# Own rows and halo of a hybrid attention block taken from a reordered x

### Which function is being tuned?

```python
xn = rms_norm(x, attn_norm_gain[l])              # x: (1, 256, 2048) float32
z = jnp.einsum('bsd,de->bse', xn, w_in[l])
q, k, v, qi, ki, wi, pu, qm = split_columns(z, IN_SPLITS)
...
a_out = dsa_sparse_attention(q, k, v, qi, ki, wi, pos)   # a query sees chunks of 64 up to its own
p_out = multiscale_pool_mixer(pu, pool_w[l], pool_scale[l])  # windows of 2, 4, 8, 16 tokens back
...
mixed = jnp.concatenate([a_out, p_out, m_out], axis=-1)
x = x + jnp.einsum('bse,ed->bsd', mixed, w_out[l])
hn = rms_norm(x, ffn_norm_gain[l])
x = x + peer_ffn(hn, ...)      # gathers rows of two tables of 16384 x 2048
```

### What was edited?

Each core gets its own x, with the chunks of 64 tokens that its queries may not see put first, the others behind them in their order. The last 128 rows then hold the core's 32 tokens and the 16 ahead of them (where there are any). The tables by row (`rope_k`, `adm`) follow the same order. `x_own` becomes the second block of x, `sel` becomes 128 x 160, the load of 48 rows goes, the separate row scales go, and the scales of the two blocks are made at their place. The second memory block's load no longer waits for the products of the own rows.

```diff
--- before.py
+++ after.py
@@ -45,8 +45,6 @@
 SHARED = (8, 4)
 NOWHERE = 65536.0
 SEL_W = T + J * T
-HALO = max(POOL_WINDOWS)
-OWN = HALO + T
 KI_W = 64 + IDX_HEADS
 ATT_TOPK = 64
 ATT_SCALE = 128.0 ** -0.5
@@ -157,7 +155,7 @@
             return cst[:, FIRST[name]:FIRST[name] + WIDTH[name]]
 
         ident, gain_a, gain_m, adm = const("ident"), const("gain_a"), const("gain_m"), const("adm")
-        sel = const("sel")[0:OWN, :]
+        sel = const("sel")
         rope_k = const("rope_k").rearrange("p (b n f) -> p b n f", b=SB, n=2)
         rope_q = const("rope_q").rearrange("p (n f) -> p n f", n=2)
         rope_ki = rope_k.rearrange("p b n (f e) -> p b n f e", e=2)[:, :, :, :, 0]
@@ -167,16 +165,15 @@
         keys = const("keys").rearrange("p (w n) -> p w n", w=2)
         iota, pool_scale, resid = const("iota"), const("pool_scale"), const("resid")
 
-        x_own, x_junk = mem_rows[0:OWN, 1, :], mem_rows[:, 0, :]
+        x_own, x_junk = x_rows[:, SB - 1, :], mem_rows[:, 0, :]
         mem_junk = tmp[:, :, :].rearrange("p a n -> p (a n)")
 
 
-        sel_r = sb("sel_r", [P, SEL_W])[0:OWN, :]
+        sel_r = sb("sel_r", [P, SEL_W])
         tmask = sb("tmask", [P, T])
         tmask4 = sb("tmask4", [P, J, T])
         rep = spare_b[:, 0:512].rearrange("p (j r t) -> p j r t", j=J, r=J)
         stat = sb("stat", [P, 100])
-        o_ssq, o_var, o_rstd = stat[0:OWN, 96:97], stat[0:OWN, 97:98], stat[0:OWN, 98:99]
         ssq, var, rstd = stat[:, 0:4], stat[:, 4:8], stat[:, 8:12]
         k_ssq, k_rs = stat[:, 12:28], stat[:, 28:44]
         km_ssq, km_rs = stat[:, 44:52], stat[:, 52:60]
@@ -298,8 +295,7 @@
         wki_hi_done, wki_lo_done, xt_hi_done = sem("wki_hi_done"), sem("wki_lo_done"), sem("xt_hi_done")
         xt_psum, xt_evac, own_psum, own_evac = sem("xt_psum"), sem("xt_evac"), sem("own_psum"), sem("own_evac")
         mt_psum, mt_evac = sem("mt_psum"), sem("mt_evac")
-        own_in, wi_psum, wi_evac = sem("own_in"), sem("wi_psum"), sem("wi_evac")
-        o_ssq_done, o_var_done, o_std = sem("o_ssq_done"), sem("o_var_done"), sem("o_std")
+        sel_in, wi_psum, wi_evac = sem("sel_in"), sem("wi_psum"), sem("wi_evac")
         ki_psum, ki_evac, ki_roped, ki_t, kiT_evac = (sem(x) for x in ("ki_psum", "ki_evac", "ki_roped", "ki_t", "kiT_evac"))
         wi_spread = sem("wi_spread")
         own1_evac, qi_roped, qi_t, qiT_evac = sem("own1_evac"), sem("qi_roped"), sem("qi_t"), sem("qiT_evac")
@@ -365,8 +361,7 @@
                 slot_free(sp, n)
                 sp.dma_start(slot(n), a["w"][n]).then_inc(slot_in[SLOT_OF[n]], 16)
                 if n == 0:
-                    sp.dma_start(x_own, a["x_own"]).then_inc(own_in, 16)
-                    sp.dma_start(sel, a["sel"]).then_inc(own_in, 16)
+                    sp.dma_start(sel, a["sel"]).then_inc(sel_in, 16)
                 if n == 2:
                     sp.dma_start(w_ki[:, :, :], a["w_ki"].rearrange("p (k n) -> p k n", k=KT)).then_inc(w_ki_in, 16)
                     sp.dma_start(cst[:, N_LATE:N_SPREAD], a["c_late"]).then_inc(late_in, 16)
@@ -379,10 +374,7 @@
                 if n in (5, 6):
                     b = n - 5
                     if b == 0:
-                        sp.wait_ge(o_ssq_done, 1)
                         sp.wait_ge(ssq_done, SB)
-                    else:
-                        sp.wait_ge(own_psum, 6)
                     sp.dma_start(mem_rows[:, b, :], a["mem"][b * P:(b + 1) * P, :]).then_inc(mem_in[b], 16)
 
             sp.wait_ge(result_done, 1)
@@ -505,7 +497,7 @@
             transpose_x()
             pe.wait_ge(xt_evac, 8)
 
-            pe.wait_ge(own_in, 32)
+            pe.wait_ge(sel_in, 16)
             for j in range(J):
                 ins = mm(bank[4][quad(j), :], sel[:, 0:T], x_own[:, j * C:(j + 1) * C], start=True, stop=True)
             ins.then_inc(resid_psum, 1)
@@ -838,17 +830,12 @@
                               scale=gain_a[:, k0 + i:k0 + i + 1])
                 ins.then_inc(xt_hi_done, 1)
             split_keys_unit(0)
-            act.wait_ge(own_in, 32)
-            run(x_junk[0:OWN, :], x_own, ACT.Square, accum_out=o_ssq).then_inc(o_ssq_done, 1)
-            act.wait_ge(o_var_done, 1)
-            run(o_rstd, o_var, ACT.Sqrt).then_inc(o_std, 1)
+            row_squares(x_rows, x_in, 0, x_junk)
+            row_std(0)
             act.wait_ge(resid_psum, 1)
             run(resid, bank[4], ACT.Copy).then_inc(resid_evac, 1)
-            act.wait_ge(o_ssq_done, 1)
-            row_squares(x_rows, x_in, 0, x_junk)
             act.wait_ge(w_ki_in, 16)
             run(w_ki_split[:, :, 0:64], w_ki[:, :, 0:64], ACT.Copy).then_inc(wki_hi_done, 1)
-            row_std(0)
             split_keys_unit(1)
 
             act.wait_ge(ki_psum, 1)
@@ -1063,18 +1050,14 @@
                               XT_hi[:, k0 + i, b * P:(b + 1) * P], ALU.mult, ALU.subtract)
                 ins.then_inc(xt_evac, 1)
             split_keys_unit(0)
-            dve.wait_ge(o_ssq_done, 1)
-            variance(o_var, o_ssq, D).then_inc(o_var_done, 1)
-            dve.wait_ge(o_std, 1)
-            link(nc.vector.reciprocal(o_rstd, o_rstd))
-            dve.wait_ge(own_in, 32)
-            ts(sel_r, sel, o_rstd, None, ALU.mult).then_inc(sel_done, 1)
+            row_rstd(0)
+            dve.wait_ge(sel_in, 16)
+            ts(sel_r, sel, rstd[:, SB - 1:SB], None, ALU.mult).then_inc(sel_done, 1)
             for m in range(6):
                 n = min(3, KT - 3 * m)
                 dve.wait_ge(own_psum, m + 1)
                 tt(ownT[:, 3 * m:3 * m + n, :], bank[6 + m % 2][:, 0:n * SEL_W].rearrange("p (k s) -> p k s", k=n),
                    gain_a[:, 3 * m:3 * m + n].unsqueeze(2).to_broadcast([P, n, SEL_W]), ALU.mult).then_inc(own_evac, 1)
-            row_rstd(0)
             dve.wait_ge(wki_hi_done, 1)
             tt(w_ki_split[:, :, 64:128], w_ki[:, :, 0:64], w_ki_split[:, :, 0:64], ALU.subtract).then_inc(wki_lo_done, 1)
             split_keys_unit(1)
@@ -1398,13 +1381,14 @@
 
     cores = []
     for c in range(CORES):
+        order = np.argsort(np.arange(S) // 64 <= c * T // 64, kind="stable")
         own = slice(c * T, (c + 1) * T)
-        sel = np.concatenate([eye[:, own]] + [pool[g][:, own] for g in range(J)], axis=1)
-        sel = np.concatenate([np.zeros((HALO, SEL_W), np.float32), sel])[c * T:c * T + OWN]
-        adm = np.where(np.arange(S // 64) <= c * T // 64, 0.0, NOT_ADMISSIBLE).astype(np.float32)
+        sel = np.concatenate([eye[:, own]] + [pool[g][:, own] for g in range(J)], axis=1)[order]
+        sel = sel[(SB - 1) * P:]
+        adm = np.where(order[::64] // 64 <= c * T // 64, 0.0, NOT_ADMISSIBLE).astype(np.float32)
         cores.append({
             "sel": sel, "adm": np.tile(adm, (P, 1)),
-            "rope_k": by_rows(rope_a), "rope_q": np.tile(rope_a[own].reshape(T, -1), (J, 1)),
+            "rope_k": by_rows(rope_a[order]), "order": order, "rope_q": np.tile(rope_a[own].reshape(T, -1), (J, 1)),
             "pad_late": np.zeros((P, 28), np.float32),
             "iota": np.tile(np.arange(TOPK, dtype=np.float32), (P, 1)),
         })
@@ -1458,14 +1442,14 @@
         "pool_w": x["pool_w"][0].transpose(1, 0, 2).reshape(P, J * P),
         "keys": np.concatenate([x["peer_sub_keys_1"][0].T, x["peer_sub_keys_2"][0].T], axis=1),
     }
-    shared = {"x": rows, "mem": x["mem"][0], "w": w, "w_ki": w_ki, "u": x["peer_u"][0], "v": x["peer_v"][0], **rows_of}
+    shared = {"mem": x["mem"][0], "w": w, "w_ki": w_ki, "u": x["peer_u"][0], "v": x["peer_v"][0], **rows_of}
     shared = {k: np.ascontiguousarray(v) for k, v in shared.items()}
     maps = []
     for c, fixed in enumerate(constants()):
         parts = {**common, **fixed}
         own = {
             "c_early": np.concatenate([parts[n] for n, _ in EARLY], axis=1),
-            "sel": fixed["sel"], "x_own": np.concatenate([np.zeros((HALO, D), np.float32), rows])[c * T:c * T + OWN],
+            "sel": fixed["sel"], "x": rows[fixed["order"]],
             "c_late": np.concatenate([parts[n] for n, _ in LATE], axis=1),
         }
         maps.append({**shared, **{k: np.ascontiguousarray(v) for k, v in own.items()}})
```

### Where does the old version spend its time?

One profiled execution on the slowest core, in us unless ns is written; L12 is line 12 of the kernel. 1 busy time (PEld: TensorE's weight loads), 2 busy tenths in 40 slices (PEclk: granted clock), 3 DMA queues, 4 the chain that ended last, 5 costly groups with the idle time before them and its releaser, 6 DMA issues.

```text
span 473.9 us, 5416 instructions; the slowest of 8 cores (469.1 to 473.9 us)
## 1 busy us (share of the span) xinstructions
PE 321.1 (68%) x2254; PEld 166.0 (35%) x2254; DVE 201.0 (42%) x362; ACT 89.9 (19%) x226; POOL 65.1 (14%) x71
## 2 busy tenths in 40 slices
PE   2698999996899989999574943040007557766655
PEld 2386657664557853357131411040002210110000
DVE  1923542236951100020100715999999999300000
ACT  2932245237321300233010000050000000000000
POOL 0000000000000000000000074041132434751000
PEclk9876999999988878887565755565556985695566
DMA  7999999999999999999999989999999999999992
GB/s 214 304 320 340 337 330 343 337 343 323 333 328 344 329 334 341 337 336 333 337 324 344 326 289 308 343 337 337 346 337 342 330 328 339 330 331 337 340 324 95
DMA packets 22064, 153.21 MB, mean 323 GB/s; under 512 B 3132, under 2 KB 3184, under 8 KB 3576
## 3 DMA queue, kind: packets, MB, share of 16 engines
q1 hardware_dynamic: 12680, 90.07, 57.2%
q0 software_dynamic: 9216, 62.79, 39.4%
q10 hardware_dynamic: 144, 0.01, 0.0%
HBM read 156.92 MB, written 0.26 MB: 332 GB/s over the span
## 4 chain that ended last, share of the span: by engine, by line
DMA 38%; PE 33%; DVE 23%; issue 2%; ACT 2%; POOL 1%; another core or an unknown queue 0%; POOLq 0%; DVEq 0%; ACTq 0%
DMA ring<-in_v,kcs 12%; DVE ring L1275 8%; PE acc L461 8%; DMA kz<-in_w 7%; DMA x_rows<-in_w 7%; PE acc L501 7%; DMA ring<-in_w 6%; DMA ring<-in_u,region_a 4%; PE bank L635 4%; DVE kcs L1281 3%; PE bank L471 2%; DVE region_b L1341 2%; PE acc L648 2%; DVE XT_lo L1062 2%; PE bank L659 2%
## 5 line engine op out<-in xcount | busy, mean ns | idle before, releaser
L781 PE MATMUL bank<-ring,region_b 128*32 128x512 f32 x176 | 37.0, 936 | 21.1 <-DMA ring<-in_v,kcs 20.3
L1275 DVE SCALAR_TENSOR_TENSOR ring<-ring,acc 128x2048 f32<-128x2048 f32 x21 | 47.6, 2282 | 5.9 <-issue 3.9
L773 PE MATMUL bank<-region_b,tmp 128*128 128x512 f32 x16 | 10.7, 757 | 51.7 <-DVE region_b L1341 51.6
L1036 DVE TENSOR_TENSOR w_lo<-ring,w_hi 128x1024 fp32r<-128x1024 f32 x16 | 19.1, 1222 | 33.9 <-ACT w_hi L795 33.9
L398 POOL IOTA kiz<- 128x128 f32 x1 | 0.2, 238 | 232.5 <-DVE region_b L1224 232.5
L417 POOL DMA_INDIRECT ring<-in_v,kcs x22 | 23.6, 1072 | 25.3 <-DVE ring L1275 19.3
L406 POOL DMA_INDIRECT ring<-in_u,region_a x21 | 20.4, 972 | 36.5 <-DVE ring L1275 15.6
L773 PEld LDWEIGHTS bank<-region_b,tmp 128*128 128x128 f32 x16 | 2.9, 218 | 58.0 <-issue 45.0
L781 PEld LDWEIGHTS bank<-ring,region_b 128*32 128x32 f32 x176 | 4.3, 133 | 53.9 <-DMA ring<-in_v,kcs 44.9
L461 PE MATMUL acc<-w_hi,XT_hi 128*128 128x512 f32 x64 | 21.6, 420 | 1.0 <-DVE w_lo L1036 1.0
L738 PE MATMUL bank<-ring,w_ki 128*32 128x256 f32 x160 | 15.4, 543 | 9.4 <-DMA ring<-in_w 8.8
(11 more groups left out here) (297 smaller groups left out, 565.1 us busy)
## 6 DMA issues: line engine op xcount, KB each, us to landing
ring<-in_w SPq DMA_DIRECT2D x64, 1024.0 KB, 26.3
x_rows<-in_w SPq DMA_DIRECT2D x5, 1024.0 KB, 26.6
ownT<-in_w SPq DMA_DIRECT2D x3, 1024.0 KB, 35.3
kz<-in_w SPq DMA_DIRECT2D x3, 1024.0 KB, 33.8
kT<-in_w SPq DMA_DIRECT2D x3, 1024.0 KB
x_rows<-in_x SPq DMA_DIRECT2D x2, 1024.0 KB, 9.6
mem_rows<-in_mem SPq DMA_DIRECT2D x2, 1024.0 KB, 13.4
mem_rows<-in_w SPq DMA_DIRECT2D x2, 1024.0 KB, 35.3
```

Of the source, the lines that this page charges most:

```text
L781: ins = mm(bank[5][quad(c), :], spread_w[g][:, k, :], slot(n)[:, c * C:(c + 1) * C], start=g == 0 and k == 0, stop=g == GROUPS - 1 and k = ...
L1036: tt(w_lo[:, kk, :], slot(n)[:, kk * 1024:(kk + 1) * 1024], w_hi[:, kk, :], ALU.subtract).then_inc(w_lo_done, 1)
L1275: stt(slot(n), slot(n), 1.0, acc[:, :], ALU.mult, ALU.mult, accum_out=routed[g]["h"][:, k:k + 1]).then_inc(u_used, 1)
```

### How fast was the old version?

| what | value |
|---|---|
| time, median of 3 runs | 475.51 us (474.7 to 475.84) |
| the profiled execution's own time | 475.84 us |
| its span on the slowest core | 473.9 us (cores: 469.1 to 473.9) |
| busy share: TensorE, VectorE, ScalarE, GpSimd | 68%, 42%, 19%, 14% |
| moved by DMA on this core | 153.21 MB, mean 323 GB/s |
| chain that ended last, by engine | DMA 38%, PE 33%, DVE 23% |
| longest DMA pieces of that chain | 41.05, 34.30, 32.99, 27.16 us |

### Faster or slower?

About level: a run takes 0.36% less time than it did.

| kernel | median | runs | ratio to before, 95% interval |
|---|---|---|---|
| before | 475.6 us | 34 | |
| changed | 473.84 us | 34 | 0.9964 [0.9951, 0.9977] |

The change made the kernel faster by 1.7 us (0.0036 x 475.6; by the interval 1.1 to 2.3 us). 474.4 us had been forecast.

What follows compares the result with a forecast made beforehand. The prediction took DMA transfers to bound the kernel, so mostly bytes count. 475.5 us less 1.0 to 1.2 us for the net bytes, with nothing from engine savings or earlier issue, gave 474.4 us, range 472.9 to 475.7 us.

Steps and rivals of the forecast that it cites:

- the price of the load: Load queue, first loads: net 0.342 MB less to move, worth 1.0 us at 339 GB/s or 1.2 us at 279 GB/s.
- Transfers bound the kernel: From 12 us on the 16 DMA engines are busy, so mostly bytes count and the end moves with the loads.
- No gain from the engines' savings: Dropping one ScalarE pass (about 2 us) buys nothing; scaled sel, near 25.3 us, still has about 4 us of slack.
- Issuing the second memory block earlier fills no hole: Second memory block, issued at 35.56 us, queues some 10 us earlier without gain; engines were busy there (share 1.01, 326 GB/s).
- The way to end slower: Slowest core's scales come after the first keys unit's end, queue runs dry: about 477 us; chance of slower 0.07.

### Why was the prediction right in direction and mechanism, and low in size?

**What made the kernel faster.** The load of 48 rows of x (384 KB), which the change takes out of the queue of loads, is the cause. With that load alone put back into the changed kernel, unused, the time went from 473.84 to 475.74 us, a ratio to the kernel before of 0.9998 [0.9977, 1.002]. With the old order of the engines and of the second memory block put back instead, and no load, it stayed at 474.14 us (0.9969 [0.9946, 0.9992]). The forecast 474.4 us and its range, 472.9 to 475.7 us, held; that the time was faster by over 0.3% had been given a chance of 0.35 and within 0.3% one of 0.58, and the measured 0.36% (0.23 to 0.49%) does not decide between them. The range is wide beside the gain, so that it held says little about the price of the load.

**Transfers bound the kernel**, so that what leaves the load queue comes off the end. Right. The DMA engines are busy from 12 us on in both kernels, and what the load queue loses at its head shows at the end: five such loads that nothing reads, added to the changed kernel, cost 11.1 us. In every kernel tried, the bytes by which the queue was behind at 44 us give the delay at the end within about 1 us. The chain of waits of the changed kernel says why TensorE's own gains don't count; these are two neighbouring pieces of it (start, duration, what):

```profile
64.87 1.90 PE bank L463 x16
66.79 26.22 DMA ring<-in_w
```

TensorE released a slot at 66.8 us, and the load into it, of 1 MB, took 26.22 us to land; in that time the DMA engines moved 8.8 MB (26.22 us x 336 GB/s), mostly loads that were queued ahead of it. The chain of the kernel before has such a piece too, 27.16 us from 86.63 us on. With so much queued, a slot that TensorE frees earlier should let its load wait longer in the queue and land no sooner; this is read from the chain, and no run tried it by itself.

**The size.** The step that was off is the price of the load: its net bytes, 0.342 MB, at 279 to 339 GB/s, were to be worth 1.0 to 1.2 us. Measured are 1.7 us, with 1.1 to 2.3 us as the interval, so the term lies at its lower edge, and the times alone do not prove it too small; the transfers do. By 44 us the changed kernel had moved 0.66 MB more of what both kernels need, worth 2.0 us, where the net bytes make 0.342 MB. The rest is that these 48 rows, written to partitions 0 to 47, are moved far below the rate of the other loads while the DMA engines are busy throughout: on the mean of the eight cores the kernel before moved 190 GB/s between 14 and 16 us (busy share 1.09), the changed kernel 331. Five such loads cost 2.2 us each; the same five to partitions 40 to 87 cost 1.4 us each; by their bytes at 337 GB/s they would cost 1.2 us each. So of the 2.2 us about half is bytes and most of the rest the place to which the load is written. The prediction had the row before its eyes: 279 GB/s at a busy share of 1.01 between 12 and 20 us. It was read as the rate of the start of the kernel, at which any load would be moved. The changed kernel moved 334 GB/s in that stretch, so it was this load that held the rate down.

The Trainium skill has a rule that fits: "SBUF — State Buffer", section "Door 1: The DMA port swizzle", says that partitions 0 to 63 reach 8 of the 16 ports through which DMA writes to SBUF, and gives 27.2 GB/s as the limit of a port. By its table four of the ports take 8 of the 48 rows each in partitions 0 to 47, which makes, as an estimate from that page, 8 x 8192 B / 27.2 GB/s = 2.4 us or 163 GB/s for a load; partitions 40 to 87 put 4 rows on each of 12 ports, an estimate of 1.2 us or 326 GB/s. By that rule the trace with the loads to partitions 0 to 47 agrees well (152 GB/s), the one with 40 to 87 in direction only (262 GB/s). What the runs show by themselves is that the place matters; that ports are the reason is the word of that page of the Trainium skill, and no run here shows it.

**No gain from the engines' savings**, since the scaled sel, though later, would still wait for TensorE. Right. The scaled sel came at 26.17 us, not the 25.3 us forecast, but the products started at 29.37 us as before, so the slack was 3.2 us, not 4. With the old order of the engines put back the kernel took 474.14 us against 473.84 us, so the savings were worth nothing that could be measured.

**Issuing the second memory block earlier fills no hole.** Right. With that block issued late again the transfers still ran at 339 GB/s and full share between 26 and 44 us. The 326 GB/s of the kernel before between 28 and 36 us, from which the forecast argued, were a little low for another reason: they go with the load of 48 rows (322 GB/s with it put back, 337 without it in either order, means of eight cores).

**The way to end slower**, scales later than the first keys unit, did not come about on the slowest core, by the same 3.2 us.

### What carries over to other kernels?

Where the load queue is busy from end to end, count what leaves the queue and look past the time of the engines that it frees. Price a load by the rate of its own stretch, cut short enough to hold little else: over 8 us the dip was 279 GB/s (one core), over 2 us 190 (mean of eight). Here a busy share of 1.0 with a dip in GB/s meant that the load in it was costly beyond its bytes: a load to 48 of 128 partitions cost up to nearly two times its bytes (2.2 us for 1.2 us), and where it lay in SBUF decided how much.

### What did the runs show of the hardware that was not expected?

- The same loads of 48 rows of 8 KB ran at 152 GB/s to partitions 0 to 47 and at 262 GB/s to partitions 40 to 87 (one core of each, 16 to 20 us, busy share 1.03 in both; means of eight cores 149 and 262 between 16 and 18 us).
- Behind such a slow load the transfers run faster for some microseconds than they do later, and then slower: 399 GB/s before, and 402 GB/s with the load put back, between 18 and 22 us, against 312 GB/s in the changed kernel; then, between 22 and 36 us, 320 GB/s in both, against 337 GB/s (means of eight cores; 309 to 328 on single cores with the load, 333 to 342 without). The fast stretch gives back 0.35 MB, and the slow one takes 0.24 MB of it away again, so that little more than 0.1 MB (0.3 us) is won back. What causes either was not tried.
